# Hyena's long convolution on frequencies half a step up: two spectrum tables in place of three

**Trace summary.** The page is one execution under the profiler, slowest core; times in us unless marked ns, Lnnn a source line. Parts: engine busy times, 40 slices in busy tenths (PEclk is TensorE's granted clock), DMA queues, the critical chain, the costliest instruction groups (busy, mean ns, idle before and its releaser), DMA issues.

```text
span 1607.9 us, 23213 instructions
## 1 busy us (share of the span) xinstructions
PE 1542.1 (96%) x9430; PEld 1445.3 (90%) x9430; DVE 847.3 (53%) x1613; ACT 658.4 (41%) x1114; POOL 16.7 (1%) x37
## 2 busy tenths in 40 slices
PE   5999999999989999999999999999998999999997
PEld 2699989998968899989989998999897789999997
DVE  5365545336684665544346554443558566555432
ACT  2544334334546543434344433333443654344431
POOL 0000000000000000000000000000000000000000
PEclk8999999999999999999999999999999999999998
DMA  7743774345602433474353367544361154333431
GB/s 276 303 144 119 274 302 177 126 169 213 199 1 105 158 118 125 167 263 142 124 188 118 120 242 292 217 136 172 140 231 57 40 176 139 125 125 123 140 126 70
DMA packets 70202, 260.66 MB, mean 162 GB/s; under 512 B 9261, under 2 KB 11598, under 8 KB 69712
## 3 DMA queue, kind: packets, MB, share of 16 engines
q1 hardware_dynamic: 64880, 241.61, 43.3%
q0 software_dynamic: 3264, 15.47, 2.4%
q10 hardware_dynamic: 1952, 2.10, 0.5%
HBM read 251.28 MB, written 6.55 MB: 160 GB/s over the span
## 4 chain that ended last, share of the span: by engine, by line
PE 83%; DVE 10%; ACT 3%; DMA 2%; issue 2%; SPq 0%; ACTq 0%; DVEq 0%
PE bank L541 25%; PE bank L543 24%; PE bank L542 24%; PE bank L550 3%; DVE x L1377 1%; DVE y L1375 1%; DVE h_lo L1316 1%; PE bank L601 1%; DMA w_raw<-w_gu 1%; PE bank L773 1%; DVE w_lo L1266 1%; DVE sb_s L1567 1%; ACT sb_s L1101 1%; ACT w_hi L990 1%; PE bank L894 1%
## 5 line engine op out<-in xcount | busy, mean ns | idle before, releaser
L541 PE MATMUL bank<-h_hi,w_hi 128*128 128x386 f32 (+1 forms) x1760 | 603.9, 343 | 14.8 <-DVE h_lo L1316 12.1
L1266 DVE TENSOR_TENSOR w_lo<-w_raw,w_hi 128x1024 fp32r<-128x1024 f32 (+2 forms) x288 | 373.5, 1297 | 457.5 <-ACT w_hi L990 455.9
L543 PE MATMUL bank<-h_hi,w_lo 128*128 128x386 f32 (+1 forms) x1760 | 596.3, 339 | 0.0
L542 PE MATMUL bank<-h_lo,w_hi 128*128 128x386 f32 (+1 forms) x1760 | 595.7, 338 | 0.0
L990 ACT ACTIVATE w_hi<-w_raw 128x1024 fp32r<-128x1024 f32 (+2 forms) x288 | 321.1, 1116 | 437.0 <-DMA w_raw<-w_gu 192.1
L541 PEld LDWEIGHTS bank<-h_hi,w_hi 128*128 128x128 f32 x1760 | 331.8, 189 | 33.3 <-DVE h_lo L1316 17.8
L542 PEld LDWEIGHTS bank<-h_lo,w_hi 128*128 128x128 f32 x1760 | 332.6, 189 | 0.0
L543 PEld LDWEIGHTS bank<-h_hi,w_lo 128*128 128x128 f32 x1760 | 332.2, 189 | 0.0
L542 PE MATMUL bank<-hid_lo,w_hi 128*128 128x384 f32 x704 | 236.6, 336 | 0.0
L543 PE MATMUL bank<-hid_hi,w_lo 128*128 128x384 f32 x704 | 236.5, 336 | 0.0
L541 PE MATMUL bank<-hid_hi,w_hi 128*128 128x384 f32 x704 | 236.5, 336 | 0.0
(11 more groups left out here) (181 smaller groups left out, 928.4 us busy)
## 6 DMA issues: line engine op xcount, KB each, us to landing
w_raw<-w_gu SPq DMA_DIRECT2D x176, 512.0 KB, 3.5
w_m<-w_mod SPq DMA_DIRECT2D x144, 512.0 KB, 6.2
w_raw<-w_dn SPq DMA_DIRECT2D x64, 704.0 KB, 4.0
w_raw<-w_in SPq DMA_DIRECT2D x26, 512.0 KB, 3.7
w_raw<-w_out SPq DMA_DIRECT2D x16, 512.0 KB, 4.3
cst<-consts POOLq DMA_DIRECT2D x8, 672.0 KB, 8.7
spc<-spec POOLq DMA_DIRECT2D x8, 576.0 KB, 4.9
spec<-f_spec POOLq DMA_DIRECT2D x2, 1280.0 KB, 9.0
```

The lines of the kernel that those rows point to most:

```text
L541: mm(out, w_hi[:, wn, c], rhs_hi, start=first, stop=False)
L542: mm(out, w_hi[:, wn, c], rhs_lo, start=False, stop=False)
L543: return mm(out, w_lo[s][:, c], rhs_hi, start=False, stop=last)
L1266: TT(w_lo[unit % RAW][:, 0:n], w_raw[unit % RAW][:, 0:n], w_hi[:, unit % HIS, 0:n], ALU.subtract).then_inc(unit_lo.sem, 1)
```

**Timings so far.**

| what | value |
|---|---|
| median of three runs | 1614.89 us |
| the three runs | 1615.18, 1614.89, 1610.94 us |
| the profiled execution's own time | 1609.78 us |
| its span in the profile | 1607.9 us |
| TensorE busy (matmul) | 1542.1 us, 96% |
| VectorE busy | 847.3 us, 53% |
| ScalarE busy | 658.4 us, 41% |
| DMA | 260.66 MB, mean 162 GB/s |
| mean granted TensorE clock | 0.992 |
| chain that ended last | PE 83%, DVE 10%, ACT 3%, DMA 2%, issue 2% |

**Task.**

```python
def hyena_filters(n, w1, b1, w2, b2, w3, freq, decay):
    ...
    h = jnp.sin(fr * (feats @ w1.astype(F32) + b1.astype(F32)))
    h = jnp.sin(fr * (h @ w2.astype(F32) + b2.astype(F32)))
    h = (h @ w3.astype(F32)).reshape(n, 2, HYENA_ORDER, HYENA_WIDTH)
    window = jnp.exp(-t[:, :, None] * jnp.abs(decay.astype(F32))[None])
    h = h * window[:, None]
    fwd, bwd = h[:, 0], h[:, 1]
    return jnp.concatenate([fwd, jnp.zeros_like(fwd[:1]), bwd[:0:-1]], axis=0)

def fft_long_conv(u, k, bias):
    n = u.shape[1]
    uf = jnp.fft.rfft(u.astype(F32), n=2 * n, axis=1)
    kf = jnp.fft.rfft(k, n=2 * n, axis=0)
    y = jnp.fft.irfft(uf * kf[None], n=2 * n, axis=1)[:, :n] / (2 * n)
    return (y + u.astype(F32) * bias.astype(F32)).astype(u.dtype)
```

**Patch.** The transform is taken at the frequencies (f + 1/2)·pi/n in place of f·pi/n. There is then no frequency 0 and no Nyquist frequency, which the kernel before packed into one column and which needed a spectrum table of its own. The real and the imaginary part of the spectrum are all that is left: six spectra of 128 frequencies a layer in place of eight. The sixth VectorE multiplication of the product reads the real table in place of the third one. The table for the filters has 1280 columns in place of 1664, a layer's spectra in DRAM 3072 columns in place of 4608, and they are stored by one transfer in place of three.

```diff
     t = np.arange(n)[:, None].astype(np.float64)
-    f = np.arange(n)[None, :].astype(np.float64)
+    f = np.arange(n)[None, :].astype(np.float64) + 0.5
     w = np.pi / n * t * f
...
-        return [re[:, i:i + P] for i in range(0, n, P)] + [im[:, i:i + P] for i in range(0, n, P)] + [ny]
-    return np.concatenate([_tiles(np.concatenate(parts(NLAT), axis=1)), np.concatenate(parts(NCTX), axis=1)], axis=1)
+        return np.concatenate([f[:, :n], 2 * f[:, n:]], axis=1)
+    return np.concatenate([_tiles(parts(NLAT)), parts(NCTX)], axis=1)
...
-                mask=768, filt=1664)
+                mask=768, filt=1280)
...
-SPEC = 3 * 2 * 512 + 3 * 512
+SPEC = 2 * 2 * 512 + 2 * 512
+NSP = SPEC // 512
...
         spc = mx("spc", [P, SPEC])
+        mo[0] += 64
...
-                pool.wait_ge(f_copied.sem, f_copied.at(layer, 8))
+                pool.wait_ge(f_copied.sem, f_copied.at(layer, NSP))
                 pool.sem_inc(pool_stage.sem, 1)
                 sp_ = f_spec[layer][:, :, :].rearrange("p a b -> p (a b)")
-                pool.dma_start(spec[layer, :, 0:2560], sp_[:, 0:2560]).then_inc(f_stored.sem, 16)
-                pool.dma_start(spec[layer, :, 2560:3072], sp_[:, 512:1024]).then_inc(f_stored.sem, 16)
-                pool.dma_start(spec[layer, :, 3072:4608], sp_[:, 2560:4096]).then_inc(f_stored.sem, 16)
+                pool.dma_start(spec[layer, :, :], sp_).then_inc(f_stored.sem, 16)
...
-                    src = f_d[l] if j in (2, 3, 6) else f_s[l]
-                    if j >= 5:
-                        last = mm(bank[o % 5][:, :], f_cst[:, 1280 + (j - 5) * P:1280 + (j - 4) * P], src[:, 0, :],
+                    src = f_d[l] if j in (2, 3, 5) else f_s[l]
+                    if j >= 4:
+                        last = mm(bank[o % 5][:, :], f_cst[:, 1024 + (j - 4) * P:1024 + (j - 3) * P], src[:, 0, :],
                                   start=True, stop=True)
...
-            spectrum(0, range(8))
+            spectrum(0, range(NSP))
             job_rows(32, range(MSLOT, KT))
-            spectrum(1, range(4))
+            spectrum(1, range(3))
             pe.wait_ge(mod_ready.sem, 1)
             job_turn(2, f_rows[:, 1, :])
-            spectrum(1, range(4, 8))
-            pe.wait_ge(f_copied.sem, f_copied.at(DEPTH - 1, 8))
+            spectrum(1, range(3, NSP))
+            pe.wait_ge(f_copied.sem, f_copied.at(DEPTH - 1, NSP))
             pe.wait_ge(shift_lo.sem, 1)
...
-            spectrum_copies(0, range(5))
+            spectrum_copies(0, range(4))
             first_hi(range(4, KT))
-            spectrum_copies(0, range(5, 8))
+            spectrum_copies(0, range(4, NSP))
...
-            spectrum_copies(1, range(3))
+            spectrum_copies(1, range(2))
             hi_part(0, 1)
-            spectrum_copies(1, range(3, 5))
+            spectrum_copies(1, range(2, 4))
             hi_part(0, 2)
...
-            spectrum_copies(1, range(5, 8))
+            spectrum_copies(1, range(4, NSP))
             hi_part(0, 3)
...
-                    A_, B_, C_ = [t[:, :, o_, :] for t in spectra(spc)[st]]
+                    A_, B_ = [t[:, :, o_, :] for t in spectra(spc)[st]]
...
-                    TT(t1, ui, C_, ALU.mult).then_inc(dve_step.sem, 1)
+                    TT(t1, ui, A_, ALU.mult).then_inc(dve_step.sem, 1)
```

More of the change, by code:

```diff
@@ L80, in _dft @@
     t = np.arange(n)[:, None].astype(np.float64)
-    f = np.arange(n)[None, :].astype(np.float64)
+    f = np.arange(n)[None, :].astype(np.float64) + 0.5
     w = np.pi / n * t * f
[L83 to L89, removed]
+    fwd = np.concatenate([np.cos(w), -np.sin(w)], axis=1)
+    inv = np.concatenate([2 * np.cos(w.T), -2 * np.sin(w.T)], axis=0) / (2 * n) / (2 * n)
     return fwd, inv
@@ L298, in build @@
         f_d = [f_d0, fx("f_d1", [P, 3, 512])]
-        f_spec = [at("f_spec0", [P, 8, 512], F32, f_sp0_at), at("f_spec1", [P, 8, 512], F32, f_sp1_at)]
+        f_spec = [at("f_spec0", [P, NSP, 512], F32, f_sp0_at), at("f_spec1", [P, NSP, 512], F32, f_sp1_at)]
         f_cst, f_neg = fx("f_cst", [P, MIX_COLS["filt"]]), fx("f_neg", [P, 4])
@@ L321, in spectra @@
         def spectra(t):
-            lat = [t[:, i * 1024:(i + 1) * 1024].rearrange("p (t o c) -> p t o c", t=2, o=ORD) for i in range(3)]
-            cx = [t[:, 3072 + i * 512:3584 + i * 512].rearrange("p (t o c) -> p t o c", t=1, o=ORD) for i in range(3)]
+            lat = [t[:, i * 1024:(i + 1) * 1024].rearrange("p (t o c) -> p t o c", t=2, o=ORD) for i in range(2)]
+            cx = [t[:, 2048 + i * 512:2560 + i * 512].rearrange("p (t o c) -> p t o c", t=1, o=ORD) for i in range(2)]
             return lat, cx
@@ L375, in build @@
         f_weights, f_win_done, f_out, f_taken = S("f_weights", 0), S("f_win_done", 1), S("f_out", 0), S("f_taken", 6)
-        f_hs, f_copied, f_stored = S("f_hs", 2), S("f_copied", 8), S("f_stored", 48)
+        f_hs, f_copied, f_stored = S("f_hs", 2), S("f_copied", NSP), S("f_stored", 16)
         coef_a0, shift_hi, shift_lo = S("coef_a0", 0), S("shift_hi", 0), S("shift_lo", 0)
@@ L502, in _ @@
             for layer in range(0, DEPTH):
-                pool.wait_ge(f_copied.sem, f_copied.at(layer, 8))
+                pool.wait_ge(f_copied.sem, f_copied.at(layer, NSP))
                 pool.sem_inc(pool_stage.sem, 1)
                 sp_ = f_spec[layer][:, :, :].rearrange("p a b -> p (a b)")
-                pool.dma_start(spec[layer, :, 0:2560], sp_[:, 0:2560]).then_inc(f_stored.sem, 16)
-                pool.dma_start(spec[layer, :, 2560:3072], sp_[:, 512:1024]).then_inc(f_stored.sem, 16)
-                pool.dma_start(spec[layer, :, 3072:4608], sp_[:, 2560:4096]).then_inc(f_stored.sem, 16)
-            pool.wait_ge(f_stored.sem, f_stored.at(DEPTH - 1, 48))
+                pool.dma_start(spec[layer, :, :], sp_).then_inc(f_stored.sem, 16)
+            pool.wait_ge(f_stored.sem, f_stored.at(DEPTH - 1, 16))
             pool.sem_inc(pool_stage.sem, 1)
@@ L585, in spectrum @@
                 for i in parts:
-                    o = 12 + 8 * l + i
-                    j = (5, 6, 7, 0, 1, 2, 3, 4)[i]
+                    o = 12 + NSP * l + i
+                    j = (4, 5, 0, 1, 2, 3)[i]
                     bank_free(o)
@@ L591, in spectrum @@
                         pe.wait_ge(f_hs.sem, l + 1)
-                    if i == 3:
+                    if i == 2:
                         pe.wait_ge(f_hs.sem, 2 + l + 1)
                         pe.wait_ge(f_taken.sem, 12)
-                    src = f_d[l] if j in (2, 3, 6) else f_s[l]
-                    if j >= 5:
-                        last = mm(bank[o % 5][:, :], f_cst[:, 1280 + (j - 5) * P:1280 + (j - 4) * P], src[:, 0, :],
+                    src = f_d[l] if j in (2, 3, 5) else f_s[l]
+                    if j >= 4:
+                        last = mm(bank[o % 5][:, :], f_cst[:, 1024 + (j - 4) * P:1024 + (j - 3) * P], src[:, 0, :],
                                   start=True, stop=True)
@@ L600, in spectrum @@
                         for kt in range(2):
-                            last = mm(bank[o % 5][:, :], f_cst[:, kt * 640 + j * P:kt * 640 + (j + 1) * P],
+                            last = mm(bank[o % 5][:, :], f_cst[:, kt * 512 + j * P:kt * 512 + (j + 1) * P],
                                       src[:, 1 + kt, :], start=kt == 0, stop=kt == 1)
@@ L963, in spectrum_copies @@
                 for i in parts:
-                    o, j = 12 + 8 * l + i, (5, 6, 7, 0, 1, 2, 3, 4)[i]
+                    o, j = 12 + NSP * l + i, (4, 5, 0, 1, 2, 3)[i]
                     act.wait_ge(f_out.sem, o + 1)
@@ L1049, in tile_steps @@
                     if layer == n == j == 0:
-                        act.wait_ge(f_stored.sem, f_stored.at(DEPTH - 1, 48))
+                        act.wait_ge(f_stored.sem, f_stored.at(DEPTH - 1, 16))
                     A(hid_hi[:, j, :], hm[:, half, :], ACT.Copy).then_inc(hid_hi_done.sem, 1)
```

**Outcome.** The kernel became faster. Over five runs the changed kernel took 1607.27 us (1605.94 to 1608.89); the kernel before took 1613.08 us over its five (1610.04 to 1615.18). The medians differ by 5.8 us.

What follows compares the result with a forecast made beforehand. The prediction took TensorE to bound the head of the program, with both layers' spectra one behind the other on the chain of waits. 2.64 us a layer, 5.28 for both, off 1614.89 us gave 1609.6 us, range 1605.0 to 1613.0.

Steps and rivals of the forecast that it cites:

- whether the rest follows: Head of the program: whether shift copies, weight splits and modulation weights keep pace with TensorE; claimed no new wait, or tenths.
- The sum: Both layers' spectra at the head: one context product (0.92 us) and one latent (1.72) fewer a layer, 5.28 us in all.
- The level: Whole kernel: 1614.89 us less 5.3 us gives 1609.6 us.
- ScalarE, VectorE and the bytes: Four copies fewer, three hidden behind TensorE; six mixer passes still; less spectrum and smaller table beside the path: nothing counted.
- The low part of the shift: Before the last spectrum's copy: ends at 61.3 us, 2.3 us before that copy starts, and moves forward with TensorE.
- The second half of the modulation rows: Rows from 50.10 us would begin at 47.46; last weight tile there at 48.4, its turn about 48.9; at most tenths' wait.
- What follows the last copy: End of the head: the first feed-forward begins behind the last spectrum's copy by ScalarE, which ended at 63.58 us.
- The strongest way to the other side: One large spectra store beside the next stage's modulation weights: 9 us later would lose the 5.3 and 3.7 more, 1618.6 us.

**Why the prediction was right.**

The main cause of the measured outcome is TensorE's work at the head of the program. The two layers' spectra stood on the path one behind the other, and the change takes one context product of 0.92 us and one latent product of 1.72 us out of each layer. The prediction had this mechanism and its size; where it asked whether the rest follows, two of its steps held with less room than it said, and one place was not looked at. With only these products and their copies left out of the kernel before, and every byte kept, it took 1607.29 us, as the changed kernel did (1607.27 us). With the products put back into the changed kernel it took 1612.48 us, as the kernel before did (1612.48 us).

- **The sum.** The prediction took 5.28 us out of the head, 2.64 us for each layer's two products. Counted from the first spectrum product, the last spectrum's copy starts 24.83 us later in the kernel before and 19.68 us in the changed one, 5.15 us less. Up to the feed-forward's first product 4.62 us are left of it, and 5.02 in the kernel that only leaves the products out. The medians fell by 5.8 us against five runs of the kernel before and by 5.2 us against twenty-five others; they can't tell 4.6 from 5.3.
- **The level.** It named 1609.6 us and 1607.27 was measured. Most of that is the base: it subtracted from 1614.89 us, the median of three runs that happened to come out high. The same sum gives 1607.8 us from the median of five runs (1613.08) and 1607.2 from that of twenty-five (1612.48). The middle of three runs that spread over 4 us was an unsteady base for a gain of 5.
- **ScalarE, VectorE and the bytes.** It counted nothing for ScalarE's four copies fewer, for the mixers, where VectorE still makes six passes, nor for a third less spectrum. With the fewer bytes alone the ratio to the kernel before was 0.9999, and from the first feed-forward product to the end the two kernels took 1541.74 and 1541.99 us. TensorE waits for the last copy at the end of the head, 0.69 us in both kernels; copies and products were never taken away one without the other.
- **The low part of the shift.** It ended 2.3 us before the last copy started, and the prediction let it move forward with TensorE. It moved by 3.4 us of the 5.15 only: in the changed kernel it ends 0.55 us before the last copy starts. That was enough here; with two more latent products a layer left out it came last, and TensorE started 0.66 us after the last copy's end.
- **The second half of the modulation rows.** The prediction had the last weight tile there half a microsecond before its turn, as it gave it the median transfer of 7.9 us. This tile's own transfer took 8.6 us in the kernel before and 9.1 in the changed one, so that slack was not there: TensorE's weight loads waited 0.2 us for it. The result, no wait or one of tenths, was right, with the rows at 1.91 us in place of 1.86; but with two more latent products a layer left out the same rows waited 3.6 us.
- **What follows the last copy.** The prediction let the first feed-forward begin behind it. One more half of modulation rows stands between, 1.93 us in the kernel before, and the new wait is there: TensorE is ready 5.15 us earlier, the loads of these weights are issued only 2.6 us earlier, and TensorE waits 0.32 us for the fourth tile, its weight loads 0.8 us. These rows take 2.46 us in place of 1.93, which leaves 4.62 us of 5.15. It is a wait of tenths, as forecast, at a place that was not looked at.
- **The strongest way to the other side** was that the one larger store delays these same weights by 9 us. It didn't: the fourth tile's transfer took 11.4 us in both kernels. That an early store holds the weights up is so in either kernel: with the first layer's store moved behind the second layer's copies the transfer took 6.5 us, the rows ran through in 1.93 us and the head was 0.5 us shorter, though the median of that kernel, 1607.70 us, shows no gain.

**What to carry to other kernels.**

Find the stretch in which the removed work lies, and measure from its own first instruction: here the two spans differed by 1.4 us and the stretch by 4.6, because the identical work ahead of it came out 3 us apart. Where weights stream beside a stretch, shortening it gains only until the weights come last: 5.3 us of products came off nearly whole, and of the next 6.9 us only 1.1. For the slack of one transfer take that transfer's own time and not the median of its group: 7.9 us was the median, and the tile that mattered took 8.6. When a gain is of the size of the runs' spread, take its base from many runs, not from the median of three.

**What the runs showed of the hardware.**

- The start of the program took several microseconds more or less. The first spectrum product began at 38.75, 41.72, 40.36, 41.65, 38.57 and 40.86 us in the six profiles, each of another kernel, with nearly the same work ahead of it; all executions of one kernel, the one before, spread over 7 us (1609.62 to 1616.71 us). Two things differ in the pair of kernel before and changed kernel: when a 1.5 KB table lands, while half-megabyte loads are under way (15.96 us and 17.32), and how long TensorE stays at the lower of its two clock levels after a wait of 2.2 us for VectorE. The granted clock was back at 1.00 from 38 us in the kernel before and only after 40 in the changed one, and the same 32 products took 1.93 and 3.02 us. The Trainium skill, "TensorE: Matmul & The Clock Gate", section "What's actually happening", says that the number of matmuls run at 1.2 GHz differs from run to run of the same kernel; the traces agree as far as they go: each is of another kernel, but the products ahead of the changed part are the same and differ in how many ran at the lower level.
- A gap can cost more than its length. In the run with four products a layer two waits of 1.8 us, 0.64 us of work apart, were followed by about 4 us at 0.54 and 0.61 of the clock; two context products took 1.36 us longer than at full clock. So the removed work was given back twice, by the waits and by what came after them.
- A store beside loads holds them up. With a 1.5 MB store of spectra running beside it, the fourth of four 512 KB weight tiles landed 11.4 us after its issue; with that store moved away, 6.5 us.
